# Norm sums added in float32, the MLP norm behind the relu, and orders from tables of planned times

**Profile.** How to read it: one execution, slowest core, us unless ns; L and a number is a source line. 1 busy time by engine, 2 the same in 40 slices (tenths; PEclk the granted TensorE clock), 3 DMA queues, 4 the chain that set the end, 5 groups by cost and what they waited for, 6 DMA issues and landing times.

```text
span 1844.5 us, 24734 instructions; the slowest of 8 cores (1814.4 to 1844.5 us)
## 1 busy us (share of the span) xinstructions
PE 1630.0 (88%) x7072; PEld 702.7 (38%) x7072; DVE 906.3 (49%) x1158; ACT 882.0 (48%) x1509; POOL 434.7 (24%) x610
## 2 busy tenths in 40 slices
PE   0666688999899998999899998899889998899997
PEld 0222233444333433344333443334334443344443
DVE  0375245544557355553655445573555536563412
ACT  1584355625564356533566255643566336652212
POOL 0121023311222123211333112221232113331231
PEclk9987889999999989999999999999899998999999
DMA  8659659864623363333533345233623344332532
GB/s 206 131 144 190 201 157 225 204 205 155 216 92 138 137 211 132 114 115 146 198 137 138 145 145 213 96 134 137 229 114 115 115 146 151 138 137 92 178 142 92
DMA packets 43331, 281.63 MB, mean 153 GB/s; under 512 B 4928, under 2 KB 4928, under 8 KB 13120
## 3 DMA queue, kind: packets, MB, share of 16 engines
q1 hardware_dynamic: 39456, 252.78, 38.1%
q0 software_dynamic: 3744, 27.26, 8.9%
HBM read 263.25 MB, written 44.04 MB: 167 GB/s over the span
## 4 chain that ended last, share of the span: by engine, by line
PE 51%; issue 14%; ACT 13%; DVE 12%; DMA 5%; POOL 4%; DVEq 1%; ACTq 1%; POOLq 0%; SPq 0%
PE bank L521 16%; PE bank L509 12%; PE bank L455 11%; PE bank L488 8%; ACT s_tr L527 6%; DVE s_acc L663 5%; DMA s_fring<-wf 3%; PE bank L416 2%; POOL s_z L827 2%; ACT s_acc L527 2%; DMA s_pv<-pv 2%; POOL s_gl L813 2%; ACT s_sq L527 2%; DVE s_acc L706 1%; DVE s_ti L702 1%
## 5 line engine op out<-in xcount | busy, mean ns | idle before, releaser
L521 PE MATMUL bank<-s_z,s_fring 128*128 128x512 bf16 x2048 | 496.5, 389 | 62.3 <-POOL s_z L827 56.5
L509 PE MATMUL bank<-s_hTb,s_fring 128*128 128x512 bf16 x2048 | 484.0, 387 | 9.5 <-DVE s_x L756 9.4
L455 PE MATMUL bank<-s_hTa,s_mring 128*128 128x512 bf16 x1792 | 449.6, 398 | 35.3 <-DMA s_mring<-ws 12.3
L827 POOL TENSOR_TENSOR s_z<-s_rt 128x512 bf16<-128x512 f32 x256 | 284.8, 1114 | 549.8 <-ACT s_rt L527 549.8
L521 PEld LDWEIGHTS bank<-s_z,s_fring 128*128 128x128 bf16 x2048 | 203.0, 100 | 329.9 <-issue 116.9
L509 PEld LDWEIGHTS bank<-s_hTb,s_fring 128*128 128x128 bf16 x2048 | 201.9, 99 | 266.0 <-issue 62.1
L527 ACT ACTIVATE s_sq<-s_x 128x512 bf16<-128x512 f32 x192 | 119.7, 626 | 352.0 <-DVE s_x L745 212.3
L756 DVE TENSOR_TENSOR s_x<-bank,s_x 128x512 f32<-128x512 f32 x256 | 173.3, 684 | 232.1 <-PE bank L521 232.0
L455 PEld LDWEIGHTS bank<-s_hTa,s_mring 128*128 128x128 bf16 x1792 | 180.8, 102 | 268.6 <-issue 101.4
L663 DVE SCALAR_TENSOR_TENSOR s_acc<-s_xh,s_pv,s_acc 128x512 f32<-128x512 f32 x192 | 183.0, 953 | 64.1 <-ACT s_acc L527 50.5
L527 ACT ACTIVATE s_rt<-bank 128x512 f32<-128x512 f32 x256 | 150.0, 591 | 110.8 <-PE bank L509 110.2
(11 more groups left out here) (55 smaller groups left out, 1058.5 us busy)
## 6 DMA issues: line engine op xcount, KB each, us to landing
s_fring<-ws SPq DMA_DIRECT2D x112, 1024.0 KB, 6.0
s_mring<-ws SPq DMA_DIRECT2D x70, 1024.0 KB, 6.4
s_x<-x SPq DMA_DIRECT2D x32, 512.0 KB, 9.9
s_fring<-wf POOLq DMA_DIRECT2D x16, 1024.0 KB, 14.9
ws<-s_fring SPq DMA_DIRECT2D x16, 1024.0 KB, 9.4
y<-s_x SPq DMA_DIRECT2D x32, 512.0 KB, 4.5
s_mring<-wf POOLq DMA_DIRECT2D x10, 1024.0 KB, 12.6
ws<-s_mring SPq DMA_DIRECT2D x10, 1024.0 KB, 11.1
```

The costliest lines, as they stand in the source:

```text
L455: mm = e.matmul(banks[pos % 2][:], lhsT=wv[:, k, k0:k0 + 128], rhs=hTa[:, k, :], start=(k == 0), stop=(k == 7))
L509: mm = e.matmul(bank[:], lhsT=wv[:, k, f0:f0 + 128], rhs=hTb[:, k, :], start=(k == 0), stop=(k == 7))
L521: mm = e.matmul(bank[:], lhsT=wv[:, f % 4, j * 128:(j + 1) * 128], rhs=zb[:, f, :], start=(f == 0), stop=(f == 7))
L827: e.tensor_tensor(out=zb[:, i % 8, :], in0=rt[n % NRT][:], in1=rt[n % NRT][:], op=ALU.mult).then_inc(g_z, 1)
```

**Old kernel.**

- time, median of 3 runs: 1851.58 us (1834.83 to 1867.15)
- profiled execution, span of its slowest core: 1844.5 us (cores: 1814.4 to 1844.5 us)
- TensorE matmuls (PE): 7072, busy 1630.0 us, 88%
- VectorE (DVE): 1158 instructions, busy 906.3 us, 49%
- ScalarE (ACT): 1509 instructions, busy 882.0 us, 48%
- GpSimd (POOL): 610 instructions, busy 434.7 us, 24%
- norm-sum matmuls (L416): 256, mean 411 ns
- relu on ScalarE (s_rt<-bank): 256, mean 591 ns
- square of the relu on GpSimd (L827): 256, mean 1114 ns

**Task.**

```python
for l in range(DEPTH):
    h = rmsnorm(x, norm_mix_g[l])
    u = jnp.einsum('bsd,dc->bsc', h, w_in[l])            # 1024 -> 3584
    gate_b, gate_c, v, x_r, g = jnp.split(u, split_pts, axis=-1)
    y_conv = gate_b * causal_dwconv(gate_c * v, conv_w[l])
    xr = causal_dwconv(x_r, rnn_conv_w[l]) + rnn_conv_b[l]
    y_rnn = rg_lru(xr, w_a[l], b_a[l], w_x[l], b_x[l], lru_lambda[l])
    y_rnn = y_rnn * jax.nn.gelu(g)
    y = jnp.concatenate([rmsnorm(y_conv, g_norm_conv[l]),
                         rmsnorm(y_rnn, g_norm_rnn[l])], axis=-1)
    x = x + jnp.einsum('bsc,cd->bsd', y, w_out[l])       # 1536 -> 1024
    h = rmsnorm(x, norm_mlp_g[l])
    z = jnp.square(jax.nn.relu(jnp.einsum('bsd,df->bsf', h, w_mlp_in[l])))   # 1024 -> 4096
    x = x + jnp.einsum('bsf,fd->bsd', z, w_mlp_out[l])   # 4096 -> 1024
return rmsnorm(x, final_norm_g)
```

**Change tried.**

- Norm sums: ScalarE still squares each tile, now into float32; the squares of a norm are added tile by tile on VectorE ("ad"), the last addition rounding to bfloat16, and one matmul with the matrix of 1/1024 sums over the channels ("sm"): five a chunk.
- MLP norm: its input is x times the gain alone, written tile by tile; VectorE evicts the relu as max(bank, 0) times the norm's factor, and ScalarE squares it. GpSimd no longer squares.
- The orders of all queues come from two tables of planned times, one for the start and one for the steady passes.
- First pass: the mixer units come in a new order over five banks, more buffers (in the still unused X[2]), the small parameters' load goes out after the first quarter of x; chunk 1's eight gate units run before chunk 0's output projection. The weights' blocks are cut anew (27 instead of 26), and casts are issued at planned places.
- The two logarithms of the gates become one instruction of 1024 columns.

```diff
-NXH, NACC, NTI, NSQ, NRT = 2, 3, 2, 2, 2
...
+NXH, NACC, NTI, NSQ, NRT = 2, 3, 2, 3, 2
+NACC_0, NTI_0 = 5, 4
...
+MIXER = [[("xr", 0), ("gc", 0), ("xr", 1), ("v", 0)],
+         [("xr", 2), ("gb", 0), ("xr", 3), ("gc", 1)],
+         [("xr", 4), ("v", 1), ("xr", 5), ("gb", 1)],
+         [("xr", 6), ("gc", 2), ("xr", 7), ("v", 2)],
+         [("gb", 2), ("gc", 3), ("v", 3), ("gb", 3)]]
+GATE = [[("gel", i) for i in range(4)], [("gel", i) for i in range(4, 8)]]
+BLOCKS = GATE + MIXER
+FIRST = [2, 0, 3, 1, 4, 5, 6]
+GATE_0 = (1, 3)
+NWIN, NWO, NMIXB = 7, 4, 11
+NBLK = NMIXB + 16
...
+PLACE_0 = [(0, 2), (0, 0), (1, 0), (0, 1), (1, 1), (1, 2), (1, 3), (0, 2), (1, 0), (1, 1), (1, 2)]
...
+START = {
+    ('ldX', 0): (0.00, 0.20, 0.30, 0.40),
+    ('ldbd', 0): (0.50,),
+    ('pre', 0): (0.60, 0.75, 25.63, 28.99, 51.70, 54.25, 62.08, 72.94),
+    ('prA', 0): (0.90, 32.17, 65.27, 81.68),
...
+    ('castW', 0): (84.99, 139.60, 144.80, 149.99, 162.85, 175.32, 187.88, 202.60, 214.19, 225.98, 236.81, 243.95,
...
+    ('gel', 1): (114.17, 115.90, 118.45, 120.19, 121.92, 123.65, 125.38, 127.11),
+    ('ysR', 0): (115.05, 115.71, 116.37, 117.03, 117.69, 118.35, 119.01, 119.67),
+    ('gelu', 1): (117.67, 118.14, 120.55, 122.28, 124.01, 125.74, 127.48, 129.21),
...
+    ('sqB', 0): (132.69, 135.29, 137.89, 140.49, 143.08, 145.68, 148.28, 150.88),
+    ('hb', 0): (132.69, 135.29, 137.89, 140.49, 143.08, 145.68, 148.28, 150.88),
+    ('adB', 0): (136.12, 138.72, 141.32, 143.91, 146.51, 149.11, 151.71),
+    ('smB', 0): (153.09,),
+    ('rsB', 0): (155.07,),
...
+BEHIND = {"W", "relu", "zsq", "add", "sqF", "adF", "smF", "rsF", "fin", "store", "ldW"}
+ITER_1, ITER_2, ITER = 151.36, 335.31, 186.98
...
+    plan = []
+    for (kind, c), whens in START.items():
+        plan += [(when, kind, c, i) for i, when in zip(tiles_of(kind), whens)]
+    for kind, whens in STEADY.items():
+        for c in range(NC):
+            if (kind, c) in START or kind == "ldW" and c == 0:
+                continue
+            n = c + 1 if kind in BEHIND else c
+            at = ITER_1 if n == 1 else ITER_2 + ITER * (n - 2)
+            plan += [(at + when, kind, c, i) for i, when in zip(tiles_of(kind), whens)]
...
-        sq = [sb(f"sq{i}", [128, T], BF16) for i in range(NSQ)]
+        sq = [sb(f"sq{i}", [128, T], F32) for i in range(NSQ)]
...
+        nAF = sb("nAF", [128, T], F32)
+        nR = sb("nR", [128, T], F32)
+        nC = sb("nC", [128, T], F32)
+        nB = [sb(f"nB{i}", [128, T], F32) for i in range(2)]
+        ssum = [sb(f"ssum{i}", [128, T], BF16) for i in range(2)]
...
+        def bank_of(c, pos):
+
+            return banks[(0, 1, 5, 6, 7)[pos % 5]] if c == 0 else banks[pos % 2]
...
+        def gelu_of(c, i):
+            return X[2][:, i, :] if c == 1 else gl[:, i, :]
...
-                        if c == 0 and i == 3:
+                        if c == 0 and i == 0:
                             e.dma_start(out=pv[:], in_=pv_d).then_inc(d_pv, 16)
-                            e.dma_start(out=bdst, in_=bd_d.rearrange("p (a c) -> p a c", c=128)).then_inc(d_bd, 16)
...
-                def add_square(bank, kind, c, i):
-
-                    n = SQ_NO[kind, c, i]
-                    e.wait_ge(a_sq, n + 1)
-                    e.matmul(bank[:], lhsT=mean1024[:], rhs=sq[n % NSQ][:], start=(i == 0), stop=(i == 7)).then_inc(p_ss, 1)
...
+                    if kind in ("smA", "smB", "smF", "smR", "smC"):
+                        n = SUM_NO[kind[2], c]
+                        e.wait_ge(v_sq, SQ_NO["sq" + kind[2], c, SQ_COUNT["sq" + kind[2]] - 1] + 1)
+                        if n > 0:
+                            e.wait_ge(a_ln, n)
+                        e.matmul(banks[4][:], lhsT=mean1024[:], rhs=ssum[n % 2][:], start=True, stop=True).then_inc(p_sum, 1)
...
-                                e.wait_ge(v_hnB, 8 * c + 8)
...
+                                e.wait_ge(v_hb, 8 * c + k + 1)
+                            elif g == 8:
+                                e.wait_ge(a_z, 32 * c + 8 * q + k + 1)
+                            rhs = hTb[:, k, :] if g < 8 else zb[:, k, :]
+                            mm = e.matmul(bank[:], lhsT=wv[:, k, f0:f0 + 128], rhs=rhs, start=(k == 0), stop=(k == 7))
                         mm.then_inc(p_W, 1)
...
+                        if i > 0:
+                            n = SQ_NO[kind, c, i]
+                            if n >= NSQ:
+                                e.wait_ge(v_sq, n + 1 - NSQ)
+                            act(sq[n % NSQ][:], src, AF.Square).then_inc(a_sq, 1)
...
+                    elif kind in ("rsA", "rsB", "rsF", "rsR", "rsC"):
+                        n = SUM_NO[kind[2], c]
+                        rs = norm_tile[kind[2]](c)
+                        e.wait_ge(p_sum, n + 1)
+                        act(rs[:], banks[4][:], AF.Ln, bias=EPS, scale=2.0 if kind == "rsC" else 1.0).then_inc(a_ln, 1)
+                        e.wait_ge(a_ln, n + 1)
+                        act(rs[:], rs[:], AF.Exp, scale=-0.5).then_inc(a_rs[kind[2]], 1)
...
+                    elif kind == "l1":
+                        e.wait_ge(a_ex, 2 * J + 2)
+                        act(rg, rg, AF.Ln, bias=1.0).then_inc(a_l1, 1)
...
-                        act(rt[n % NRT][:], banks[5 + (64 * c + i) % 3][:], AF.Relu).then_inc(a_rl, 1)
...
+                    elif kind == "zsq":
                         n = relu_no(c, i)
...
+                        e.wait_ge(v_rl, n + 1)
+                        act(zb[:, i % 8, :], rt[n % NRT][:], AF.Square).then_inc(a_z, 1)
...
+                    elif kind in ("adA", "adB", "adF", "adR", "adC"):
+                        norm, last = kind[2], SQ_COUNT["sq" + kind[2]] - 1
+                        n = SQ_NO["sq" + norm, c, i]
+                        acc = norm_tile[norm](c)
+                        e.wait_ge(a_sq, n + 1)
+                        if i == 1:
+                            e.wait_ge(a_first[norm], c + 1)
+                        else:
+                            e.wait_ge(v_sq, SQ_NO["sq" + norm, c, i - 1] + 1)
+                        if i < last:
+                            e.tensor_tensor(out=acc[:], in0=acc[:], in1=sq[n % NSQ][:], op=ALU.add).then_inc(v_sq, 1)
+                        else:
+                            m = SUM_NO[norm, c]
+                            if m >= 2:
+                                e.wait_ge(p_sum, m - 1)
+                            e.tensor_tensor(out=ssum[m % 2][:], in0=acc[:], in1=sq[n % NSQ][:], op=ALU.add).then_inc(v_sq, 1)
...
-                        stt(hTb[:, i, :], xs, pv[:, PV_GMLP + i:PV_GMLP + i + 1], rsB[:], ALU.mult, ALU.mult).then_inc(v_hnB, 1)
...
+                        times(hTb[:, i, :], xs, pv[:, PV_GMLP + i:PV_GMLP + i + 1]).then_inc(v_hb, 1)
+                    elif kind == "relu":
+                        n = relu_no(c, i)
+                        e.wait_ge(p_W, 64 * c + i + 1)
+                        e.wait_ge(a_rs["B"], c + 1)
+                        if n >= NRT:
+                            e.wait_ge(a_z, n + 1 - NRT)
+                        stt(rt[n % NRT][:], banks[5 + (64 * c + i) % 3][:], 0.0, nB[c % 2][:], ALU.max, ALU.mult).then_inc(v_rl, 1)
...
+                def cast_mix(n):
+                    blk = block_of(0, n)
+                    w = 3072 if n >= NWIN else 4096
+                    if n == 0:
+                        e.wait_ge(d_x[0][2], 16)
+                    elif n >= NWIN:
+                        mix_done(e, mix_before(n))
+                        e.wait_ge(d_kept[block_of(0, mix_before(n))], 16)
+                    e.dma_start(out=mix_slot(n)[:, 0:w], in_=wf_d[blk][:, 0:w]).then_inc(d_mc[n], 16)
...
-                    elif kind == "z":
-                        n = relu_no(c, i)
-                        e.wait_ge(a_rl, n + 1)
-                        e.tensor_tensor(out=zb[:, i % 8, :], in0=rt[n % NRT][:], in1=rt[n % NRT][:], op=ALU.mult).then_inc(g_z, 1)
```

More of the change, by code:

```diff
@@ L10 @@
 ALU = mybir.AluOpType
-AX = mybir.AxisListType
 SEQ = 4096
@@ L19, with block_of, units_of @@
 NMLP = 4
-NXH, NACC, NTI, NSQ, NRT = 2, 3, 2, 2, 2
[L24 to L30, removed]
+NXH, NACC, NTI, NSQ, NRT = 2, 3, 2, 3, 2
+NACC_0, NTI_0 = 5, 4
+MIXER = [[("xr", 0), ("gc", 0), ("xr", 1), ("v", 0)],
[4 rows of a table added]
+GATE = [[("gel", i) for i in range(4)], [("gel", i) for i in range(4, 8)]]
[4 more added lines that the diff above has]
+NBLK = NMIXB + 16
+COLUMN = {"gel": 20, "xr": 12, "gc": 4, "v": 8, "gb": 0}
+PLACE_0 = [(0, 2), (0, 0), (1, 0), (0, 1), (1, 1), (1, 2), (1, 3), (0, 2), (1, 0), (1, 1), (1, 2)]
+BEFORE_0 = {7: 0, 8: 2, 9: 4, 10: 5, 13: 7}
+KEPT_BY = {13: 7, 14: 1, 15: 3}
+def block_of(c, p):
+    if p >= NWIN:
+        return p
+    return FIRST[p] if c == 0 else p
+def units_of(c):
+    return [u for p in range(NWIN) for u in BLOCKS[block_of(c, p)]]
+UNITS = [units_of(c) for c in range(NC)]
+POS = [{u: n for n, u in enumerate(UNITS[c])} for c in range(NC)]
+UNIT_KINDS = ("gel", "xr", "gc", "v", "gb")
 PV_CW = 0
```

(147 more changed lines are left out.)

647 lines of the change are left out of this document (362 added, 285 removed), and 16 rows, old and new, of tables (START, STEADY).

**Estimate beforehand.** The prediction took TensorE to bound the steady passes. From 1851.6 us it subtracted 70 us for the passes and 60 us for the start, giving 1721.6, about 1720 us, range 1665 to 1785.

**After the run.** The edit saved 10.6% of the run time.

The changed kernel takes 1641.3 us (median of 4 runs, 1639.26 to 1641.74) against 1843.2 us for the kernel before in the same comparison: ratio 0.894, 95% interval 0.888 to 0.900. The forecast was 1720 us with a range of 1665 to 1785: the direction was right, but the time fell further than the lower end of the range. Some executions are slower, with a lower granted clock on the cores of one die: the ratio leaves out the slowest of the kernel before (1867.15 us) as one of these, and since cores 4 to 7 of its profiled execution had a lower clock (0.945 to 0.948) than cores 0 to 3 (0.958 to 0.966), core 2 is compared with core 2 where it matters.

What follows compares the result with a forecast made beforehand.

Steps and rivals of the forecast that it cites:

- off the path if the order holds: Steady passes: VectorE's added work, 160 of 203 us, stays below TensorE and costs no time if the queue order holds.
- the sum for the passes: Steady passes: 10 of 15.8 us saved a pass, as the savings overlap; 70 us over seven passes.
- the 31 matmuls fewer: TensorE, steady passes: 853 matmuls instead of 884, at 0.224 us each, save 7.0 us a pass.
- the waits for GpSimd's square: Second MLP matmuls: their waits, 40.8 us in 1200 us or 7.3 us a pass, lose their slow step.
- those for the norms' squares: Norm matmuls: their waits for the squares, 8.4 us or 1.5 us a pass, mostly go.
- the starting point of the sum: Time of the kernel before, from which the forecast's savings were subtracted: 1851.6 us.
- I count 60 us: Start, before the first MLP unit at 226 us: two waits shrink, saving 60 us together.
- for the small parameters: Start: a wait of 30.5 us should shrink, as their load goes out earlier and ahead of the casts.
- for the casts of the MLP weights: Start: a wait of 47.1 us should shrink, as chunk 1's gate units no longer stand in front of them.
- 160 of 203 us a pass: VectorE, steady passes: 32 relu evictions and 31 additions add some 49 us to some 111 us.
- The way to a slower time: VectorE's order delays evictions freeing three MLP banks; TensorE waits 25 us more a pass, about 1895 us; slower over 2%: 0.04.

**Why the prediction was right in direction and too small.**

**The main cause is the order of the queues in the steady passes, and it was not counted.** A steady pass is the mixer of one chunk with the MLP of the chunk before it. With its new order alone, all work left on its engines, the kernel before fell from 1827 to 1743.1 us (ratio 0.954), 84 of the 186 us between 1827 us and the changed kernel's 1641.3. With the old order put back into the steady passes, and all else as changed, the kernel took 1806.6 us (ratio 0.9895): of the 10.6% that the whole change gained, 1.0% was left, no more than the start accounts for. The prediction treated the order as a risk ("off the path if the order holds"), and its sum had no term for it.

How an order costs time is seen in the timeline of the kernel before (start, us, engine and operation, idle time before it and what ended it; the "taps" below are the three multiply-adds of the short convolution ahead of the recurrence, on VectorE):

```profile
896.92 0.68 DVE L702 TENSOR_TENSOR s_ti<-s_ti,s_acc 128x512 f32<-128x512 f32 x1
897.15 0.63 ACT L527 ACTIVATE s_xrb<-s_acc 128x512 bf16<-128x512 f32 x1 [2.73 <-DVE s_acc L663]
897.68 0.58 ACT L527 ACTIVATE s_rt<-bank 128x512 f32<-128x512 f32 x1
897.77 1.28 DVE L706 TENSOR_TENSOR_SCAN s_acc<-s_a,s_hstate,s_ti 128x512 f32<-128x512 f32 x1 [0.17 <-DVE s_ti L702]
...
899.19 0.19 POOL L809 COPY s_hstate<-s_acc 128x1 f32<-128x1 f32 x1 [3.59 <-DVE s_acc L706]
899.36 1.26 POOL L813 TENSOR_TENSOR s_gl<-s_acc,s_gl 128x512 f32<-128x512 f32 x1
900.57 0.19 POOL L819 COPY s_cvh<-s_histA 128x2 f32<-128x2 f32 x1
900.71 1.04 POOL L827 TENSOR_TENSOR s_z<-s_rt 128x512 bf16<-128x512 f32 x1
...
901.89 0.53 PE L521 MATMUL bank<-s_z,s_fring 128*128 128x512 bf16 x1 [4.94 <-POOL s_z L827]
```

TensorE stood still for 4.94 us. The wait is named after GpSimd's square, but the square itself is 1.04 us of it. The relu before it (897.68) stood in ScalarE's queue behind a cast that had waited 2.73 us for VectorE's taps; the square stood in GpSimd's queue behind a copy that waited for the scan, and a product of 1.26 us. Both belong to the recurrence and neither was needed by the square. With the new order alone, GpSimd still squaring, the same steps stand like this:

```profile
724.23 0.19 POOL L945 COPY s_hstate<-s_acc 128x1 f32<-128x1 f32 x1 [1.54 <-DVE s_acc L842]
724.41 1.27 POOL L949 TENSOR_TENSOR s_gl<-s_acc,s_gl 128x512 f32<-128x512 f32 x1
725.35 0.60 ACT L663 ACTIVATE s_rt<-bank 128x512 f32<-128x512 f32 x1
726.09 2.05 POOL L963 TENSOR_TENSOR s_z<-s_rt 128x512 bf16<-128x512 f32 x2 [0.41 <-ACT s_rt L663]
```

The copy and the product are done before the relu is, and the square follows it at once.

**The step that failed is the sum for the passes: 7.0 us for the 31 matmuls fewer, the waits for GpSimd's square "lose their slow step", 7.3 us, and those for the norms' squares 1.5 us; "I count 10 of 15.8 us, over seven such passes 70 us".** The stretch of the passes, from the first to the last matmul of the MLP's first half, gave 130 us (core 2 of both kernels, 1563.9 and 1433.6 us). In the old order each of these terms is worth less than nothing: with the norm sums moved alone the kernel was 0.9% slower than the kernel before, with the MLP part moved alone (relu on VectorE, square on ScalarE) 1.2% slower. Work taken from TensorE or from the slow engine turned into waits: TensorE of core 2 waited 53.2 us from 500 to 1300 us in the kernel before, 79.0 us with the norm sums moved and 64.3 us with the MLP part moved. With the new order alone it was 15.8 us.

So of the about 79 us between the forecast and the measured 1641.3 us, 60 are the passes, less 7 us for the start, which was forecast at 60 us and gave 53. The rest, 25 us, is the starting point of the sum: it began at 1851.6 us, and the kernel before took 1827 us in the comparisons with the single edits.

In the new order the moved work does pay. Of the 186 us, the start is 53 and the order alone 84; about 49 us, 2.7%, are left for all else: the moved work, the two logarithms in one instruction, buffers and weight blocks. With the square alone put back on GpSimd, in the changed kernel, it took 1683.9 us, 42.6 us more, so nearly all of that needs GpSimd's square gone. The 31 matmuls alone seem to bring next to nothing even there: a pass is 197.2 us with them gone and GpSimd squaring, 196.2 us with both as before. That run keeps an order made for a short square, and the relu on VectorE, so the matmuls' share is not settled. The parts also depend on each other: the order was worth 84 us with the old division of work and 165 us with the new one (1806.6 against 1641.3 us).

**What would have shown the size.** The bare matmuls can be read from the changed kernel: 24 of them in a row in 5.19 us, 0.216 us each. The Trainium skill, "TensorE: Matmul & The Clock Gate", section "Back-to-back issue gap", gives N/2.4 + 2.5 ns from start to start for an isolated matmul, 215.8 ns for 512 columns, and about 131 ns for 512 columns in a sustained stream of weight loads and matmuls; the trace agrees with the first and not with the second, though each matmul here has its weight load (6824 of each).

At 0.216 us the 884 matmuls of an old pass are 190.9 us, and the pass of 210.4 us (core 2 of the kernel before) had 19.5 us over them, 14.0 of them waits (53.2 us in 3.8 passes). The prediction priced two waits, for GpSimd's square and for the norms' squares, 8.8 us a pass. The others of the kernel before are another 5.5 us a pass (TensorE's waits from 500 to 1700 us: us, times, longest):

```profile
PE bank L470 <- ACT s_xrb L527: 12.4, 11, 1.7
PE bank L509 <- DVE s_x L756: 7.3, 13, 1.2
PE bank L455 <- DVE s_cvh L720: 6.8, 6, 1.2
PE bank L521 <- DVE s_x L756: 4.3, 10, 0.7
```

It also took the matmul's price as 0.224 us, a busy time that has a clock of 0.98 in it. The better question was what stands between the pass and its bare matmuls: now 853 are 184.2 us, and 189.5 us leaves 5.3 us over.

**The clock belongs to the order too.** From 500 to 1300 us the granted clock was 0.97 to 0.98 on the cores before and 1.00 after; it was also 1.00 with the new order alone and with the square back on GpSimd, and 0.97 with the old order put back. In these windows of 8 us of the kernel with the old order put back, the clock falls right behind a gap of TensorE (columns: busy us and instructions of PE, PEld, DVE, ACT and POOL, then granted clock, DMA share, GB/s):

```profile
728.00:736.00 8.00, 3.32 (x15) 1.25 (x13) 7.42 (x11) 5.35 (x10) 1.29 (x3) 0.92 0.66 230
736.00:744.00 8.00, 7.93 (x25) 3.12 (x26) 7.05 (x11) 4.50 (x8) 0.95 (x2) 0.66 0.00 0
744.00:752.00 8.00, 8.00 (x39) 3.64 (x38) 7.65 (x13) 2.66 (x5) 0.00 (x0) 1.00 0.35 131
```

After a window with 3.32 us of work, TensorE is busy for 7.93 us and does 25 matmuls, where the next one, full and at clock 1.00, holds 39; 0.66 means that much of the middle window went at 1.2 GHz, the rest at 2.4. Such a gap is paid once as a gap and again as slow matmuls.

**"I count 60 us" for the start: right, 53 us.** The prediction named two waits: for the small parameters, and for the casts of the MLP weights, in front of which chunk 1's gate units no longer stand. With the parameters sent earlier and the casts held back behind three quarters of x, in the kernel before, the time fell by 22 us. The rest fits the second: chunk 1's gate units now stand ahead of the output projection, and the time from the projection's start to the MLP's is 22.5 us, where it was 62 us with the parameters' edit alone. No kernel moved the gate units alone, so this half is argued from the traces, not shown.

**VectorE was forecast at 160 of 203 us a pass: right in kind, too dear.** It is busy 588 us in 800, 139 us of a pass of 189. The estimate priced the relu evictions at 0.78 us each and they took 0.69. It also left out that VectorE gets faster when GpSimd works less: the taps took 946 ns before and 750 ns with the MLP part alone moved, in the same order, GpSimd being busy 194 and 58 us of 800; in the changed kernel they took 802 ns, and 889 ns with GpSimd squaring there. The Trainium skill, "SBUF — State Buffer", section "Who interferes with whom", says that only the port pair shared by these two engines contends, as an exclusive lock; the taps' times are in line with it.

**The way to a slower time did not come, but its mechanism is real.** "VectorE's static order delays the evictions" is what the kernel with the new division of work in the old order shows: TensorE waited for VectorE's evictions 24.7 us in 800 (13.6 and 11.1), and a pass is 216 us, against 210.4 before. The forecast put this at 25 us a pass more than counted; it is some 26 us more than the 189.5 us of the changed kernel.

**What to carry to other kernels.**

When every engine works a static queue and TensorE is about 90% busy, compare the pass with its bare matmuls before pricing single waits; if much is missing and the waits are spread over many releasers, try another order before another division of work. Read a wait as "what stood ahead of the releaser in its own queue", not as "the releaser is slow". Change the order and the division of work together: here the norm sums and the MLP part cost 0.9% and 1.2% in the old order, while in the new one all that was left beside order and start gained about 2.7%.
